# Input projection of a two-layer hybrid decoder: pairs of output tiles by seven half products, and a new order of norm, rope and gate work

## The chip, the cores and the metric

The kernel runs on one core of a Trainium2 chip. The metric is the time of one execution in microseconds (us). A core has five engines that run their own instruction streams and meet at semaphores: TensorE (PE, with its weight loads as PEld), VectorE (DVE), ScalarE (ACT), GpSimd (POOL) and SyncE (SP, which issues most of the DMAs). PE writes only to PSUM, eight banks of 512 fp32 columns; everything else lies in SBUF. All products are fp32.

## What is computed

Two decoder layers, for 512 prompt tokens and 8 sample tokens that share the weights (520 token columns). In each layer

```
pr = project(rms_norm(x, norm1_g), pos, w_in, q_norm_g, k_norm_g)   # x 520 x 1024, w_in 1024 x 3096
x  = x + merge_heads(pr, o_sb, o_ret, o_nsa3, w_out)                # three kinds of attention heads
x  = x + sq_relu_mlp(x, norm2_g, w_up, w_down)                      # 1024 -> 4096 -> 1024
```

The projection's 3096 columns are the queries, keys and values of stick-breaking heads, of retention heads (q, k, v and a gate `r_g`, with rope on q and k), of sparse attention (`n_q` and three pairs of keys and values, with RMS norm and a partial rope on `n_q` and the keys) and 24 columns of mixing gates `n_g` (sigmoid). Keys and values are also outputs of the kernel.

## The kernel before

`program` runs four stages in each layer, each a block whose end all engines wait for: `project`, `stick_breaking_and_retention`, `sparse_attention` and `mix_and_mlp`. Activations lie feature by feature: `xtv` holds the normed x as eight blocks of 128 features x 520 tokens.

**The products of the projection** (lines 540 to 553). Six chunks of 512 columns of `w_in`, in the order `CHUNKS`, each a 2 MB item in a ring of three slots; a chunk has four output tiles of 128 features, so 24 units. A unit is 16 products: two halves of 260 tokens (H), eight blocks of 128 input features each, one weight load and one 260-column product at a time. ACT copies the unit out of PSUM (L644), PE turns it back to token rows by five transposes (`turn_back`, L536), ACT copies those into `proj` (`take_back`, L631), which lies in `big`.

**What else runs in the stage.** On SP the small loads (`small_loads`, L832): 33 transfers, gains, tables, page numbers, that all engines know by one semaphore `small_ready`. On DVE, in this order: the norm of x (L695 to L709, which makes `xtv`), the wait for the small loads (L714), four casts (L715 to L718), five small operations that make the row indices of the gathers (L719 to L723), 16 item sums (L729), squares and sums of the query and key heads (L737 to L739), their roots, norm and rope of the queries by token tile (L750 to L755, rope at L453 to L458), the gates (L760 to L764, two reciprocals each), rope and decay of the retention q and k (L774). On POOL: gathers of 16 items of cached keys and values (`gather_cmp`, L300, in four buffers), each multiplied with position weights (L790) and then summed by DVE; the next gather is issued when the item before is summed. Then norm and rope of the keys (L802 to L808).
PE pools an item (L559) behind each of eight units, maps the pooled items (L564, L567), makes the 24 gate columns (L575, L578, L583), and behind unit 19 it turns all sparse queries and keys in one block (`turn`, L525, ten turns of four or two blocks for five token tiles): these are called q/k turns here. Five more turns, of retention q and k, follow behind the last unit.

**The MLP stage already has the other form** (`mix_and_mlp`, L2034 to L2115, L2270 to L2362). There two output tiles (column halves 0 and 1), two halves of the input blocks (even, odd) and two token halves make a 2 x 2 by 2 x 2 product of blocks. Seven block products, each four 260-column products of PE, give what eight give in the plain form. They need sums and differences of weight blocks (DVE, `weight_sums`, L2276 to L2281, four of 512 columns in each pair), sums of activations (L2291 to L2296, four of 1040 columns, once), copies of partial sums from PSUM in between (ACT, L2207, called snaps) and additions of a partial sum to a copy (DVE, L2301, L2335, L2362, called combines).

Of the kernel before, what the change touches and what calls it, by code (L numbers as in the profile page):

```python
# [10 lines left out]
ALU = mybir.AluOpType  # L11
# [118 lines left out]
class Decoder:  # L130
# [160 lines left out]
    def cmp_buffer(self, i):  # L291

        at = (2080, 3104, 4160, 5184)[i % CMP_BUFS]
        return self.ttf[:, at:at + 1024]
# [165 lines left out]
    def project(self):  # L460
        nc, l, pj = self.nc, self.l, self.proj
        mm_done, fm_ready = self.sem("proj_mm"), self.sem("proj_features_copied")
# [4 lines left out]
        exps, var_ready, root, rs_ready = (self.sem(s) for s in ("gate_exp", "head_var", "head_root", "head_rstd"))  # L467
        n1_var, n1_root, n1_r, xn_ready = self.sem("n1_var"), self.sem("n1_root"), self.sem("n1_r"), self.sem("n1_x")
# [4 lines left out]
        C_ITEMS, C_FROM = 2 * NB, 6  # L473
        c_sum = [self.spare[:, 896 + P * x:896 + P * (x + 1)] for x in range(2)]
        c_pl = self.cmp_buffer(0)[:, 0:512]
# [3 lines left out]


        units = [(c, f) for c in CHUNKS for f in range(4)]
        U, TAIL = len(units), 12
        only_sample = lambda u: units[u][0] == 0 and units[u][1] < 2
        for c in range(6):
            self.freed[c] = ((mm_done, 4 * (c + 1)),) if c + SLOTS <= IT_KW else ()

        fm = lambda u: self.tt[:, units[u][1] if units[u][0] == 0 else u % 2, :]
        ms = self.stat[:, 5:75]
        msv = ms.rearrange("p (t h) -> p t h", t=TILES)
        rs = self.scr[:, 2576:2646]  # L490
        rsv = rs.rearrange("p (t h) -> p t h", t=TILES)
        tmp70 = self.scr[:, 2496:2566]
        sq = self.spare[:, 0:896].rearrange("p (h d) -> p h d", d=HD)
        e_rg = self.scr[:, 0:1280].rearrange("p (t n) -> p t n", t=TILES)
        tq = [self.scr[:, 1280 + 256 * i:1536 + 256 * i] for i in range(4)]
        tail_fm = self.scr[:, 1280:1280 + P]
        tk = [self.scr[:, 2304 + 48 * i:2352 + 48 * i] for i in range(4)]
# [5 lines left out]
        with nc.Block(no_gpsimd_drain=True) as block:  # L503
# [10 lines left out]
            def _(pe):  # L514
                ident = self.c("ident")
                v = 0

                def turn(t, blocks):

                    nonlocal v  # L520
                    n = rows(t)
                    if v >= 2:
                        pe.wait_ge(t_copied, v - 1)
                    for j, c0 in enumerate(blocks):
                        ins = pe.transpose(self.ps[:, 4 + v % 2, j * P:j * P + n], pj[0:n, t, c0:c0 + P],  # L525
                                           ident[0:n, 0:n])
                    ins.then_inc(turned, 1)
                    v += 1

                def turn_back(u):  # L530

                    pe.wait_ge(fm_ready, u + 1)
                    if u >= 1:
                        pe.wait_ge(out_ready, u)
                    for t in range(4 if only_sample(u) else 0, TILES):
                        ins = pe.transpose(self.ps[0:rows(t), 6 + t // 4, (t % 4) * P:(t % 4 + 1) * P],  # L536
                                           fm(u)[:, cols(t)], ident)
                    ins.then_inc(back_done, 1)

                for u, (c, f) in enumerate(units):  # L540
                    if f == 0:
                        self.wait_item(pe, u // 4)
                    w = self.slot(u // 4).rearrange("p (k n) -> p k n", k=KD)
                    if u >= 2:
                        pe.wait_ge(fm_ready, u - 1)
                    for half in range(2):
                        for k in range(KD):
                            if u == 0:
                                pe.wait_ge(xn_ready, KD * half + k + 1)
                            ins = pe.matmul(self.ps[:, 2 * (u % 2) + half, 0:H], w[:, k, f * P:(f + 1) * P],  # L550
                                            self.xtv[:, k, half * H:(half + 1) * H], start=(k == 0),
                                            stop=(k == KD - 1))
                    ins.then_inc(mm_done, 1)
                    if u >= 1:
                        turn_back(u - 1)
                    if C_FROM <= u < C_FROM + C_ITEMS // 2:
                        for i in range(2 * (u - C_FROM), 2 * (u - C_FROM) + 2):
                            pe.wait_ge(c_summed, i + 1)
                            ins = pe.matmul(self.ps[:, 5, i * 32:(i + 1) * 32], c_sum[i % 2], self.c("blk_ind32"), start=True,  # L559
                                            stop=True, skip_group_check=True)  # L560
                            ins.then_inc(c_pooled, 1)
                    if u == C_FROM + C_ITEMS // 2 + 1:
                        pe.wait_ge(c_pool_copied, 1)
                        pe.matmul(self.ps[:, 5, 0:256], self.phi_k[:], c_pl[:, 0:256], start=True, stop=True,  # L564
                                  skip_group_check=True)
                        for half in range(2):
# [1832 lines left out]
```

## Time and profile before

| | |
|---|---|
| median of 3 runs (lowest to highest) | 1884.0 us (1882.71 to 1889.55) |
| the profiled execution, its own time | 1879.55 us |
| its span, first to last instruction | 1877.8 us |
| busy share of the span: PE, PEld, DVE, ACT, POOL | 92%, 74%, 48%, 28%, 29% |
| mean granted TensorE clock | 0.944 of full speed |
| projection, first layer, PE's first product to the next stage | 27.5 to 228.6 us |
| projection, second layer | 949.5 to 1150.2 us |

Times in rows are microseconds from the start of the span unless marked ns. A row of a timeline has its start, how long it lasted, engine, line of the kernel, operation, output and inputs with their shape, how many records it merges, and in brackets how long the engine had been idle before it and what ended that. A product in fp32 has two records on PE. Rows of PE overlap at their ends, so the distance of two starts tells the pace. A row of groups has the records' number, the busy time, the mean of one in ns and the idle time before them. DVE, ACT and POOL rows of less than a microsecond hold some start-up time that the next operation overlaps.

### The profile page before, as it was taken

The page shows a single profiled execution, that of the slowest core. Times are in us where ns is not written, and L with a number is a line of the kernel's source. Part 1 is how long each engine was busy: PE and PEld are TensorE (multiplying, and loading weights), DVE is VectorE, ACT ScalarE, POOL GpSimd, SP SyncE. Part 2 cuts the span into 40 slices and gives each one's busy share as a digit, 9 for nine tenths or more (in the row PEclk, how much of TensorE's full clock was granted, in tenths as well). Part 3 has the DMA queues.
Part 4 walks back from the last instruction along what each step waited for, and adds up shares of the span by engine and source line. Part 5 has one row for each costly group of instructions (what it writes and reads, how often), then busy time and mean ns, then how long its engine had stood idle before and what let it go on. Part 6 is the DMA issues. An engine that isn't in the chain of part 4 may idle for free. (4 is left out here: it accounts for less than half of the span.)

```text
span 1877.8 us, 24981 instructions
## 1 busy us (share of the span) xinstructions
PE 1728.2 (92%) x9202; PEld 1384.3 (74%) x9202; DVE 897.5 (48%) x1721; ACT 517.3 (28%) x1309; POOL 550.8 (29%) x750
## 2 busy tenths in 40 slices
PE   6999877788889999999989998787889899999998
PEld 5888754445678888888878887444548788888887
DVE  4258355863554434343324655568435543444433
ACT  2121344456422201111111223355562211111102
POOL 0466201622122222222307461036112222121223
PEclk7999977989899999999999998798899999999999
DMA  6641041537322222222256214036371222222223
GB/s 215 232 173 46 1 126 71 183 117 246 92 90 90 90 84 72 73 87 90 90 170 218 90 41 106 21 124 236 112 236 46 78 73 75 89 90 90 90 90 136
DMA packets 107961, 210.25 MB, mean 112 GB/s; under 512 B 28160, under 2 KB 37168, under 8 KB 103360
## 3 DMA queue, kind: packets, MB, share of 16 engines
q1 hardware_dynamic: 92976, 141.52, 22.3%
q0 software_dynamic: 13824, 67.12, 10.2%
q8 instruction: 76, 1.25, 0.3%
q14 instruction: 45, 0.37, 0.1%
q10 hardware_dynamic: 1040, 0.00, 0.0%
HBM read 199.93 MB, written 17.06 MB: 116 GB/s over the span
## 5 line engine op out<-in xcount | busy, mean ns | idle before, releaser
L550 PE MATMUL ps<-xt,ring 128*128 128x260 f32 x1536 | 349.4, 386 | 8.8 <-DVE xt L709 8.8
L550 PEld LDWEIGHTS ps<-xt,ring 128*128 128x128 f32 x1536 | 291.0, 192 | 54.2 <-issue 9.9
L2207 ACT ACTIVATE tt<-ps 128x260 f32<-128x260 f32 x108 | 41.8, 387 | 354.9 <-PE ps L2103 236.2
L2207 ACT ACTIVATE scr<-ps 128x260 f32<-128x260 f32 x108 | 41.8, 387 | 354.7 <-PE ps L2103 228.1
L644 ACT ACTIVATE tt<-ps 128x520 f32<-128x520 f32 x48 | 29.0, 603 | 313.7 <-PE ps L550 313.7
L729 DVE TENSOR_REDUCE big<-tt 128x128 f32<-128x1024 f32 x32 | 61.5, 1945 | 108.0 <-POOL tt L790 56.6
L1510 DVE TENSOR_REDUCE small<-ps 128x1 f32<-128x512 f32 (+3 forms) x128 | 56.8, 486 | 89.5 <-PE ps L1354 89.5
L2149 POOL TENSOR_TENSOR x_fm<-x_fm,scr 128x260 f32<-128x260 f32 x60 | 50.7, 845 | 157.8 <-DVE scr L2362 54.2
L2149 POOL TENSOR_TENSOR x_fm<-x_fm,tt 128x260 f32<-128x260 f32 x58 | 47.9, 826 | 164.4 <-DVE tt L2362 71.2
L1369 PEld LDWEIGHTS ps<-cst,xt 128*128 128x128 f32 x328 | 39.1, 153 | 73.9 <-ACT xt L1432 46.5
L2049 PE MATMUL ps<-big,ring 128*128 128x260 f32 x384 | 92.3, 382 | 0.0
L2039 PE MATMUL ps<-big,ring 128*128 128x260 f32 x384 | 92.3, 382 | 0.0
L2069 PE MATMUL ps<-big,ring 128*128 128x260 f32 x384 | 92.0, 382 | 0.0
L1369 PE MATMUL ps<-cst,xt 128*128 128x128 f32 x328 | 65.4, 314 | 28.5 <-ACT xt L1432 19.2
L1422 ACT ACTIVATE xt<-ps,small 128x512 f32<-128x512 f32 (+3 forms) x128 | 67.4, 526 | 69.7 <-DVE small L1510 68.9
L2069 PEld LDWEIGHTS ps<-big,ring 128*128 128x128 f32 x384 | 73.0, 190 | 11.2
L2039 PEld LDWEIGHTS ps<-big,ring 128*128 128x128 f32 x384 | 73.0, 190 | 11.2
L2049 PEld LDWEIGHTS ps<-big,ring 128*128 128x128 f32 x384 | 72.9, 190 | 11.3
L1432 ACT ACTIVATE xt<-xt,small 128x512 f32<-128x512 f32 (+3 forms) x128 | 64.9, 557 | 33.4 <-DVE small L1495 33.4
L1922 POOL TENSOR_TENSOR tt<-ring,tt 128x1024 f32<-128x1024 f32 (+1 forms) x32 | 58.0, 1819 | 52.1 <-DVE scr L1756 38.3
L286 POOL DMA_INDIRECT ring<-in_cache_sb_k,row_i x16 | 15.7, 979 | 150.7 <-POOLq L900 136.7
L2175 POOL TENSOR_TENSOR big<-big 128x260 f32<-128x260 f32 x16 | 11.8, 736 | 161.6 <-ACT big L2212 161.6
(431 smaller groups left out, 3564.6 us busy)
## 6 DMA issues: line engine op xcount, KB each, us to landing
ring<-in_w_up SPq DMA_DIRECT2D x16, 2048.0 KB, 8.3
ring<-in_w_down SPq DMA_DIRECT2D x16, 2048.0 KB, 7.8
ring<-in_w_in SPq DMA_DIRECT2D x15, 2048.0 KB, 10.6
ring<-in_state_win_k SPq DMA_DIRECT2D x2, 2048.0 KB, 8.3
ring<-in_state_win_v SPq DMA_DIRECT2D x2, 2048.0 KB, 10.1
ring<-in_w_out SPq DMA_DIRECT2D x4, 1024.0 KB, 6.2
ring<-in_w_out SPq DMA_DIRECT2D x8, 512.0 KB, 9.0
out_s_win_k<-in_state_win_k SPq DMA_DIRECT2D x2, 2044.0 KB
```

The source lines that it names most:

```text
L550: ins = pe.matmul(self.ps[:, 2 * (u % 2) + half, 0:H], w[:, k, f * P:(f + 1) * P], self.xtv[:, k, half * H:(half + 1) * H], start=(k == 0) ...
L729: dve.tensor_reduce(c_sum[i % 2], self.cmp_buffer(i).rearrange("p (i n) -> p n i", i=8), AXX, ALU.add).then_inc(c_summed, 1)
L1369: ins = pe.transpose(turn_bank(g)[:, b * P:(b + 1) * P], prob[slot(w, g)][:, b * P:(b + 1) * P], self.c("ident"))
L1422: act.activation(pr[:, 0:nk], bank(u, g)[:, 0:nk], ACT.Exp, bias=nmax[slot(u, g)], accum_out=rsum[:, slot(u, g):slot(u, g) + 1]).then_inc( ...
L1432: act.activation(pr, pr, ACT.Copy, scale=rcp[:, k:k + 1]).then_inc(normed, 1)
L1510: dve.tensor_reduce(nmax[slot(u, g)], bank(u, g)[:, 0:(qt + 1) * P], AXX, ALU.max, negate=True).then_inc(nmax_ready, 1)
L1922: pool.tensor_tensor(prod[half][:, 0:n * 256].rearrange("p (i n) -> p i n", i=n), self.slot(IT_K + b)[:, half * 1024:half * 1024 + n * 256 ...
L2039: ins = pe.matmul(bank(u, 0), w[:, lo(k), 0, :], mv[:, lo(k), h0], start=(k == 0), stop=True, skip_group_check=True)
L2049: ins = pe.matmul(bank(u, 1), w[:, hi(k), 0, :], mv[:, hi(k), h0], start=(k == 0), stop=True, skip_group_check=True)
L2069: ins = pe.matmul(bank(u, 0), w[:, hi(k), 1, :], tv[:, 3, k, :], start=False, stop=True, skip_group_check=True)
L2149: pool.tensor_tensor(x, x, t, ALU.add).then_inc(done, 1)
L2207: act.activation(tmp(u, j), bank(u, 0), ACT.Copy).then_inc(done, 1)
```

## The change

It changes `cmp_buffer` and `project`, nothing else.

- **Products.** The first pair of output tiles (p = 0) is computed as before. Pairs 1 to 11 are computed by seven block products of four: in the order in which PE issues them 1, 2, then 4 and 3 of the pair before, then 6, 5, 7. Product 6 of a pair waits for ACT's first snap (`n_1`), three weight sums of DVE (`s_ready`) and, in pair 1, all four sums of x (`t_ready`). Product 4 of a pair waits for the third snap, product 3 for DVE's combine `e22` and the fourth weight sum.
- **DVE** makes four sums of x behind the row indices (so behind the wait for the small loads), and in each pair four weight sums and three combines. Its other work stands in the loop over the pairs, between the fourth weight sum and the combine `e22`: casts in pair 1, four item sums in each of pairs 3 to 6, head sums in 7, roots and two query tiles in 8, three query tiles in 9, rope of three retention tiles in 10, of two in 11 and two gate tiles there; three gate tiles follow behind the loop.
- **ACT** makes three snaps and one plain copy in each pair, and the squares of the heads (before on DVE). **POOL** gets the decay and gate products (before on DVE), behind its keys.
- **q/k turns** come one at a time, three blocks each, between the products of pairs 10 and 11, each behind ACT's copy of the one before.
- **Buffers.** Sums of weights lie in free columns of `proj`, sums of x in `tt` and `scr`, gather buffers in `tt` and the fifth tile of `proj`, eight item sums instead of two; copies out of PSUM use `tt[0:4]`. A pair has half of the PSUM banks; turned-back tiles use bank 3, all side products bank 7.
- A slot of the weight ring is free when product 4 of its second pair and all its sums are done.

The core of the diff:

```diff
         for c in range(6):
-            self.freed[c] = ((mm_done, 4 * (c + 1)),) if c + SLOTS <= IT_KW else ()
+            self.freed[c] = ((m_f, 2 * c + 1), (s_ready, 4 * (2 * c + 1))) if c + SLOTS <= IT_KW else ()
...
+                def p4_p3(p):
+                    w = weights(p)
+                    pe.wait_ge(n_3, p)
+                    for k in range(4):
+                        ins = pe.matmul(bank(p, 0), w[:, hi(k), 1, :], x_sum[3][:, k, :], start=False, stop=True,
+                                        skip_group_check=True)
+                    ins.then_inc(m_f, 1)
+                    pe.wait_ge(e22, p)
+                    pe.wait_ge(s_ready, 4 * p)
+                    for k in range(4):
+                        ins = pe.matmul(bank(p, 2), w_sum[3][:, k, :], self.xtv[:, hi(k), h1], start=False, stop=True,
+                                        skip_group_check=True)
+                    ins.then_inc(m_g, 1)
...
+                for p in range(1, NP):
...
+                    p1(p)
+                    if p in QK_TURNS:
+                        turn_qk()
+                    p2(p)
+                    if p in QK_TURNS:
+                        turn_qk()
...
+                    if p >= 2:
+                        p4_p3(p - 1)
+                    if p in QK_TURNS:
+                        turn_qk()
+                    if POOL_FROM <= p < POOL_FROM + 4:
+                        pool_keys(p - POOL_FROM, 0)
+                    pe.wait_ge(n_1, p)
+                    pe.wait_ge(s_ready, 4 * p - 1)
+                    if p == 1:
+                        pe.wait_ge(t_ready, 4)
+                    for k in range(4):
+                        ins = pe.matmul(bank(p, 0), w_sum[1][:, k, :], x_sum[1][:, k, :], start=False, stop=True,
+                                        skip_group_check=True)
+                    ins.then_inc(m_c, 1)
...
+                    turn_back(2 * p - 2)
...
+                    pe.wait_ge(n_2, p)
+                    for k in range(4):
+                        ins = pe.matmul(bank(p, 0), w_sum[2][:, k, :], x_sum[2][:, k, :], start=False, stop=True,
+                                        skip_group_check=True)
+                    ins.then_inc(m_e, 1)
+                    turn_back(2 * p - 1)
...
+                p4_p3(NP - 1)
+                turn_ret(0)
+                turn_ret(1)
+                turn_back(2 * NP - 2)
+                turn_back(2 * NP - 1)
+                for t in range(2, TILES):
+                    turn_ret(t)
...
                 dve.wait_ge(self.small_ready, self.n_small)
-                dve.tensor_copy(self.ident_b[:], self.c("ident"))
...
                 link(dve.tensor_copy(self.row_f[:], self.pages[:]))
...
+                dve.wait_ge(xn_ready, 2 * KD)
+                x = self.xtv
+                dve.tensor_tensor(x_sum[0], x[:, LO, h1], x[:, LO, h0], ALU.subtract).then_inc(t_ready, 1)
+                dve.wait_ge(t_ready, 1)
+                dve.tensor_tensor(x_sum[1], x[:, HI, h1], x_sum[0], ALU.subtract).then_inc(t_ready, 1)
+                sums_123(1)
+                dve.tensor_tensor(x_sum[2], x[:, HI, h1], x[:, LO, h1], ALU.subtract).then_inc(t_ready, 1)
+                dve.wait_ge(t_ready, 2)
+                dve.tensor_tensor(x_sum[3], x[:, HI, h0], x_sum[1], ALU.subtract).then_inc(t_ready, 1)
+                for p in range(1, NP + 1):
+                    if p < NP:
+                        dve.wait_ge(m_b, p)
+                        dve.wait_ge(n_1, p)
+                        combine(p, 2 * p, h0, 1, e11)
+                    if p >= 2:
+                        dve.wait_ge(m_g, p - 1)
+                        combine(p - 1, 2 * p - 2, h1, 2, e12)
+                    if p < NP:
+                        sum_4(p)
...
+                    if SUM_FROM <= p < SUM_FROM + 4:
+                        sum_items(p - SUM_FROM)
+                    if p == SQUARES_AT:
+                        head_sums()
+                    if p == NORM_AT:
+                        head_roots()
+                        queries(0)
+                        queries(1)
...
+                    if p == 11:
+                        for t in range(3, TILES):
+                            ret_rope(t)
+                        make_gates(0)
+                        make_gates(1)
+                    if p < NP:
+                        dve.wait_ge(m_e, p)
+                        dve.wait_ge(n_3, p)
+                        combine(p, 2 * p + 1, h1, 2, e22)
+                    if p + 1 < NP:
+                        sums_123(p + 1)
+                for t in range(2, TILES):
+                    make_gates(t)
```

## Rows read from the trace of the kernel before

**Rows 1.** Timeline of PE, the projection of the first layer.
```profile
43.70 0.71 PE L536 MATMUL ps<-cst,tt 128*128 128x128 f32 x5
44.25 7.18 PE L550 MATMUL ps<-xt,ring 128*128 128x260 f32 x32
51.26 0.71 PE L536 MATMUL ps<-cst,tt 128*128 128x128 f32 x5
...
187.25 0.82 PE L525 MATMUL ps<-cst,big 128*128 128x128 f32 x6
...
193.49 7.28 PE L550 MATMUL ps<-xt,ring 128*128 128x260 f32 x32
...
222.42 0.71 PE L536 MATMUL ps<-cst,tt 128*128 128x128 f32 x5
```
**Rows 2.** Busy time of a stretch of the MLP stage (stretch, length, engines with records, clock).
```profile
601.10:737.86 136.76, 136.76 (x625) 118.56 (x624) 57.07 (x113) 22.39 (x61) 30.87 (x41) 1.00 0.26 92
```
**Rows 3.** Timeline of DVE, start of the projection, first and second layer.
```profile
51.36 0.23 DVE L715 CAST ident_b<-cst 128x128 bf16<-128x128 f32 x1 [16.63 <-DMA g<-in_norm_g]
...
51.87 0.17 DVE L719 CAST row_f<-pages 128x8 f32<-128x8 int32 x1
...
52.69 0.15 DVE L723 TENSOR_SCALAR row<-row 128x1 f32<-128x1 f32 x1
...
971.07 0.23 DVE L715 CAST ident_b<-cst 128x128 bf16<-128x128 f32 x1 [14.33 <-DMA g<-in_norm_g]
```
**Rows 4.** Sums on DVE in the MLP stage: a group of x sums, then weight sums.
```profile
L2291 DVE TENSOR_TENSOR tt<-xt 128x1040 f32<-128x1040 f32 x1 | 1.2, 1236 | 0.0
...
601.65 0.68 DVE L2276 TENSOR_TENSOR tt<-ring 128x512 f32<-128x512 f32 x1
...
603.57 0.69 DVE L2281 TENSOR_TENSOR tt<-ring,tt 128x512 f32<-128x512 f32 x1
```
**Rows 5.** Timeline of PE, second layer, behind the first two units.
```profile
965.28 0.71 PE L536 MATMUL ps<-cst,tt 128*128 128x128 f32 x5
```
**Rows 6.** Busy time and granted clock from PE's first product (columns as rows 2).
```profile
27.50:31.90 4.40, 4.40 (x11) 3.51 (x12) 4.29 (x12) 0.00 (x0) 0.00 (x0) 0.52 0.41 87
```
**Rows 7.** Timeline of all engines in the MLP stage, DVE and POOL.
```profile
511.00 0.43 DVE L2347 TENSOR_TENSOR big<-big 128x260 f32<-128x260 f32 x1
511.11 2.90 POOL L2170 TENSOR_TENSOR sq_sum<-sq_sum,big 128x520 f32<-128x520 f32 x2 [2.74 <-ACT big L2253]
511.35 1.51 DVE L2349 TENSOR_TENSOR big<-big 128x260 f32<-128x260 f32 x1
```
**Rows 8.** Items: POOL's gathers in its timeline, DVE's item sums as a group.
```profile
80.08 0.97 POOL L300 DMA_INDIRECT tt<-in_cache_cmp_k,row_i  x1 [0.16 <-issue]
...
83.60 0.97 POOL L300 DMA_INDIRECT tt<-in_cache_cmp_k,row_i  x1 [0.16 <-issue]
...
L729 DVE TENSOR_REDUCE big<-tt 128x128 f32<-128x1024 f32 x32 | 61.5, 1945 | 108.0 <-POOL tt L790 56.6
```
**Rows 9.** Queries on DVE (first of tiles 0, 1), keys on POOL (first, last).
```profile
151.73 0.69 DVE L750 TENSOR_TENSOR big<-big,scr 128x512 f32<-128x512 f32 x1
...
154.93 0.70 DVE L750 TENSOR_TENSOR big<-big,scr 128x512 f32<-128x512 f32 x1
...
151.78 0.91 POOL L802 TENSOR_TENSOR big<-big,scr 128x128 f32<-128x128 f32 x1 [23.55 <-DVE scr L743]
...
192.66 0.17 POOL L808 COPY scr<-scr 8x1 f32<-8x1 f32 x1
```
**Rows 10.** Rope (group) and a gate tile on DVE; ACT's last copies of the stage.
```profile
L454 DVE TENSOR_TENSOR scr<-big,cst 128x256 f32<-128x256 f32 x4 | 1.7, 420 | 0.0
...
167.92 0.27 DVE L760 TENSOR_SCALAR scr<-scr 128x256 f32<-128x256 f32 x1
...
170.31 0.42 DVE L764 TENSOR_TENSOR big<-big,scr 128x256 f32<-128x256 f32 x1
...
226.85 1.35 ACT L611 ACTIVATE tt<-ps 128x512 f32<-128x512 f32 x3 [0.33 <-PE ps L525]
```

More of the change, by code:

```diff
@@ L493, in project @@
[L493 to L497, printed above, removed]
+        tmp70 = self.scr[:, 2656:2726]
+        sq_q = [pj[:, 2 * x, 1024:1536].rearrange("p (h d) -> p h d", d=HD) for x in range(2)]
+        sq_k = [pj[:, 2 * x + 1, 1024:1408].rearrange("p (h d) -> p h d", d=HD) for x in range(2)]
@@ L499, in kview @@
+        e_rg = [self.slot(4)[:, 256 * t:256 * (t + 1)] for t in range(TILES)]
+        tq = [self.scr[:, 2080 + 64 * i:2144 + 64 * i] for i in range(4)]
+        t_ret = [self.spare[:, 256 * i:256 * (i + 1)] for i in range(4)]
+        tail_fm = self.scr[:, 2336:2336 + P]
+        tk = [self.scr[:, 2464 + 48 * i:2512 + 48 * i] for i in range(4)]
         def kview(t, n):
@@ L535, in turn_back, with pool_keys @@
                     for t in range(4 if only_sample(u) else 0, TILES):
-                        ins = pe.transpose(self.ps[0:rows(t), 6 + t // 4, (t % 4) * P:(t % 4 + 1) * P],
-                                           fm(u)[:, cols(t)], ident)
+                        dst = self.ps[:, 3, t * P:(t + 1) * P] if t < 4 else sample_bank(u)
+                        ins = pe.transpose(dst, fm(u)[:, cols(t)], ident)
                     ins.then_inc(back_done, 1)
[L540 to L545, printed above, removed]
+                def pool_keys(n, step):
+                    for i in range(4 * n + 2 * step, 4 * n + 2 * step + 2):
+                        pe.wait_ge(c_summed, i + 1)
+                        if i == 0:
+                            pe.wait_ge(tail_read, 2)
+                        if i == NB:
+                            pe.wait_ge(c_pool_copied, 1)
+                        at = P + 32 * (i % NB)
+                        pe.matmul(self.ps[:, 7, at:at + 32], c_sum[i % 8], self.c("blk_ind32"), start=True, stop=True,
+                                  skip_group_check=True).then_inc(c_pooled, 1)
@@ L546, in _ @@
+                self.wait_item(pe, 0)
+                w = weights(0)
+                for x in range(2):
                     for half in range(2):
                         for k in range(KD):
-                            if u == 0:
+                            if x == 0:
                                 pe.wait_ge(xn_ready, KD * half + k + 1)
-                            ins = pe.matmul(self.ps[:, 2 * (u % 2) + half, 0:H], w[:, k, f * P:(f + 1) * P],
-                                            self.xtv[:, k, half * H:(half + 1) * H], start=(k == 0),
-                                            stop=(k == KD - 1))
@@ L553, in _ @@
[L553 to L561, printed above, removed]
@@ L685, in _ @@
+                    if p == SQUARES_AT:
+                        head_squares(4)
+                    if p == GATES_AT:
+                        for t in range(2, TILES):
+                            gate_exps(t)
+                for t in range(2, TILES):
+                    copy_ret(t)
             @block.vector
@@ L777, in _ @@
+                for t in range(2, TILES):
+                    make_gates(t)
             @block.gpsimd
```

433 lines of the change are left out of this document (292 added, 141 removed).

## Prediction

> **What bounds the kernel now.** Read first the table above: TensorE (PE) is busy for 92% of the span, no other engine for half of it. An average tells nothing of one stage, so read PE's timeline of the projection next [rows 1]: an output tile is 16 products (32 records) from 44.25 to 51.26 us, so 7.01/16 = 0.438 us a product, then five turning transposes in 0.55 (43.70 to 44.25), then the next tile with no idle time. PE stands still only in the block of q/k turns (187.25 to 193.49) and behind the last product at 222.42. So PE's own work sets the time of this stage, and fewer products are time saved as long as nothing else becomes late. That seven-product pairs can run without a gap is seen in the MLP stage: 136.76 us, 136.76 of them busy, for 624 records, 0.438 us a product again [rows 2]. There VectorE (DVE) has 57 us of work in 137. In the projection it also has item sums, norms, ropes and gates, which are now put between the links that PE waits for. So the last view to read is DVE beside POOL.
>
> **The change, step by step, for one layer.** *Products.* Eleven of twelve pairs need 28 instead of 32: 44 x 0.438 = **-19.3 us**.
>
> *q/k turns.* 30 transposes took 6.24 us with their waits; six take 0.82, so 30 take 4.1, and spread over pairs 10 and 11 their waits lie beside products: **-2.1**.
>
> *The start.* After the plain pair (ends 43.70) PE can do only products 1 and 2 of pair 1, to 43.70 + 8 x 0.438 = 47.2. Product 6 needs the x sums and three weight sums. DVE makes them in program order behind the wait for all small loads, and that wait ends at 51.36 on a DMA [rows 3]; today nothing urgent stands behind it. Then come the row indices (51.87 to 52.69 + 0.15, 0.97), four x sums of the MLP stage's form at 1.24 (4.9) and three weight sums (601.65 to 603.57, 1.92) [rows 4]: 51.36 + 7.8 = 59.2. PE waits **12.0 us**. Second layer: the plain pair ends 965.28 [rows 5], products end 968.8, the loads land at 971.07 [rows 3], sums are ready at 978.9: **10.1 us**. I find nothing to hide this. The bounds are 11 and 13: all durations are of the same shapes.
>
> *The clock after that wait.* From its start at 27.50 PE ran 4.4 us at a granted clock of 0.52, mostly the 1.2 of its two levels (1.2 and 2.4 GHz), behind idle time [rows 6]; that loses 4.4 x 0.48 = 2.1 us. I take **+2.1** (bounds 0 and 4, if it falls for longer).
>
> *Pairs 3 to 5, item sums.* PE's path in a pair is 12.3 us of products, 1.1 of turns and about 0.4 of four small item products (0.11 each, as a transpose): 13.8. DVE must in the same time do three combines (0.43 each, the 260-column row of [rows 7]), four weight sums (2.5) and four item reduces at 1.95 [rows 8]: 11.6. That would fit. But POOL makes an item every 3.52 us (gather to gather, 80.08 to 83.60), and it issues the next gather only when the item before has been summed, so it is two items ahead when DVE arrives: 1.95 + 3.52 + 3.52 + 1.95 = 10.9 instead of 7.8, and DVE's path is 14.7. The weight sums, too, read two SBUF operands while POOL's product of 3.52 - 0.97 - 0.16 = 2.4 us runs. What that costs is in the MLP stage: the same 260-column operation took 0.43 alone and 1.51 when a POOL operation had started before it [rows 7]. Two such meetings in a pair at half a POOL product, 1.2 each, make 17.1, so 3.3 more than PE's path. I take 3 for pairs 4 and 5 and half for pair 3, which DVE enters idle; pair 6 has no gathers left to wait for: **+7.5**. Bounds: 0 (11.6 fits) and 17 (three pairs, both meetings whole). The Trainium skill has the meeting as a rule (SBUF — State Buffer, section "SBUF: two separate sides"): a DVE operation with two SBUF inputs and a GpSimd operation take a shared port pair for the whole instruction, and the later one waits. To the letter it would give the upper bound here, and more where short operations meet (the fourth rival); by the rows I stay at 7.5.
>
> *Pairs 7 to 9.* Squares, roots and queries: three tiles of queries at 3.2 [rows 9] less the 0.4 of a dropped copy, plus 3.8 of sums and combines, make 12.2 against 13.4 on PE; the five squares' sums less. Nothing, with 1 us to spare; if that cover is gone, each us late is one lost.
>
> *Pair 11.* Behind product 3 of pair 10 DVE has a combine and a sum (1.0), two ropes of six operations at 0.42 (5.0), two gate tiles (167.92 to 170.31, so 2.4 each) and the combine that product 3 of pair 11 needs (0.4): 11.2 [rows 10]. PE has products 6, 5, 7, 4 (7.0) and turns (1.1), and no next pair in between: **+3.2** (bounds 0 and 8: the last q/k turn needs POOL's keys, 40.9 us for five tiles [rows 9], which come due about there).
>
> *The end.* Today the stage ends 226.85 + 1.35 - 222.42 = 5.8 us behind the last product's tile [rows 1, 10]. Then it will be a combine (0.4), three gate tiles (7.2) and POOL's 256-column product, a quarter of 2.4 (0.6): 8.2, and the next stage waits for all engines: **+2.5**. PE idles there, so the next stage may begin at the low clock: 0 to 2.1, **+1**.
>
> *The rest.* ACT's copies of partial sums have the MLP stage's form, where they opened no gap; PE's next four products (1.75) hide each, and a later one would stop PE by as much. Squares move to ACT (28% busy), the decay and gate products to POOL, behind its keys and ahead of the last turns. SP's loads are issued in the old order; a weight slot is freed about half a pair later, some three pairs before its next use. The gathers stay right behind the row indices. All of these are taken at 0; the pieces of the bounds above hold them.
>
> **Sum.** First layer -19.3 - 2.1 + 12.0 + 2.1 + 7.5 + 3.2 + 2.5 + 1.0 = +6.9; second, with 10.1, +5.0. So +11.9: the profiled execution (1879.55: 1877.8 of span and 1.75 around it) would become 1891.5. It lies 4.5 under the median of the runs; on the median of 1884.0 the forecast is **1896 us**. 0.5%, about what a measurement of this kernel can tell from no change, is 9.4 us.
>
> **The rivals.** *DVE and POOL do not meet, and items come in time.* Then pairs 3 to 5 cost nothing: 11.9 - 15 = -3, **1881 us**, not slower. It decides at a DVE path of 13.8 us in a pair; without POOL's pace and the meetings it is 11.6. For it speaks that queries beside POOL's keys held 3.2 us a tile; against it the 1.51 above. 0.25.
> *All of DVE's late work hides*: pair 11 and the clocks as well (6.4 + 6.2 less): -16, **1868**. Only the start is left. Against it: pair 11's sum has no gap to put 3.2 us in. 0.10.
> *POOL's keys become late.* Last needed some 45 us behind their start, they take 41 today; beside fuller DVE work a third more (13.6) leaves 10 on PE's path in each layer: +32, **1916**. 0.17.
> *Each operation shuts the other engine out for its whole length.* A tile of keys is 24 POOL operations, 40.9/120 = 0.34 each; if each of a tile's eight query operations waited for one, a tile would take 5.9, pair 9 21.5 instead of 13.4, pair 8 some 3 more, and the keys some 10: +21 a layer, **1938**. The row says 3.2 for a tile, so 0.04. This is the page's rule above to the letter; the trace agrees with it for a long POOL operation and not for the many short ones.
> That the products are not saved can be left out: the loop issues seven groups of four.
>
> **How the numbers follow.** The forecast's case has 0.40, its own range 1888 to 1905 (bounds of the start and the clock, 1 to 5 us in each of pairs 4 and 5); 0.04 is for what I do not see. Faster by over 0.5% (under 1874.6): the second rival and some of the first's tail, 0.15. Within: most of the first rival and the forecast's lower quarter, 0.35. Slower: the rest, 0.50. The range reaches from near the second rival to the third, 1870 to 1918; it leaves out a tenth on each side.
>
> **What would show it.** PE's timeline: a wait of 12 us ahead of pair 1's product 6 in the first layer, 10 in the second, released by DVE, and a granted clock near 0.5 behind it; waits of 2 to 4 us ahead of product 3 or 6 in pairs 4 to 6, released by DVE's combine or sums, with weight sums over 1 us long; none in pairs 7 to 9; 3 us ahead of the last product 3; DVE's reciprocals and POOL last in the stage; 1360 records of 260 columns instead of 1536. Wrong it is if DVE's wait for the small loads ends much earlier, if the weight sums stay at 0.7 beside POOL, or if a wait stands on POOL's keys in pair 11.

## The result, and the profile after

The changed kernel takes **1918.8 us** (median of 4 runs, 1916.1 to 1920.4); beside it the kernel before took 1884.8 (1882.7 to 1889.6). The ratio is 1.0175 (95% interval 1.0151 to 1.0200): slower by 34 us. The forecast was 1896 with a range of 1870 to 1918, so the direction was right, and the price 23 us too small.

Execution against execution, from the first product of a stage to the first product of the next (us):

| stretch | before | after | change | forecast |
|---|---|---|---|---|
| projection, first layer | 201.1 | 217.3 | +16.2 | +5.9 |
| rest of the first layer | 720.9 | 723.9 | +3.0 | +1.0 |
| projection, second layer | 200.7 | 214.5 | +13.8 | +4.0 |
| rest of the second layer | 716.9 | 720.0 | +3.1 | +1.0 |
| finish | 10.8 | 12.9 | +2.1 | 0 |
| span | 1877.8 | 1916.1 | +38.3 | +11.9 |

Around the span lie 4.3 us instead of 1.75. The page says where to look: products of line 669 (product 6) now stand behind most of PE's new idle time, and DVE's busy share rose from 48% to 52%, POOL's from 29% to 31%.

```profile
PE 1717.6 (90%) x9026; PEld 1369.6 (71%) x9026; DVE 988.3 (52%) x1863; ACT 537.5 (28%) x1387; POOL 590.0 (31%) x770
...
L669 PE MATMUL ps<-tt,big 128*128 128x260 f32 x176 | 53.6, 457 | 43.4 <-DVE scr L981 22.9
```

PE's timeline of the first layer's projection answers to [rows 1]. In brackets stands the idle time ahead of a group and what ended it.

```profile
43.08 1.92 PE L602 MATMUL ps<-xt,ring 128*128 128x260 f32 x8
...
58.83 3.81 PE L669 MATMUL ps<-tt,big 128*128 128x260 f32 x8 [12.07 <-DVE scr L981]
62.42 2.99 PE L675 MATMUL ps<-tt,big 128*128 128x260 f32 x8
65.25 0.71 PE L584 MATMUL ps<-cst,tt 128*128 128x128 f32 x5
...
103.61 2.02 PE L623 MATMUL ps<-xt,big 128*128 128x260 f32 x8 [0.77 <-DVE tt L918]
...
109.26 3.53 PE L669 MATMUL ps<-tt,big 128*128 128x260 f32 x8 [3.27 <-DVE big L907]
112.62 1.92 PE L675 MATMUL ps<-tt,big 128*128 128x260 f32 x8
...
127.34 1.99 PE L669 MATMUL ps<-tt,big 128*128 128x260 f32 x8 [2.12 <-DVE big L907]
...
147.72 3.81 PE L669 MATMUL ps<-tt,big 128*128 128x260 f32 x8 [5.53 <-DVE big L907]
151.32 2.92 PE L675 MATMUL ps<-tt,big 128*128 128x260 f32 x8
154.07 0.71 PE L584 MATMUL ps<-cst,tt 128*128 128x128 f32 x5
...
230.11 0.32 PE L551 MATMUL ps<-cst,big 8*128 8x8 f32 x3 [1.73 <-POOL scr L1057]
...
234.40 3.04 PE L623 MATMUL ps<-xt,big 128*128 128x260 f32 x8 [2.02 <-DVE tt L918]
...
244.85 0.61 PE L1165 MATMUL ps<-sb_neg_b,ident_b 128*128 128x128 bf16 x8 [1.89 <-PEq L524]
245.39 4.12 PE L1170 MATMUL ps<-tt 64*128 64x512 f32 x16
```

PE waits in three places: 12 us at the start of pair 1, 2 to 5.5 us ahead of product 6 in pairs 4 to 6, and at the end. From one group's start to the next, four products take 1.75 to 1.83 us at the full clock; the two groups behind the first long wait take 3.59 and 2.83, 2.8 us more than two such groups. In the first 7 us behind that wait the granted clock is 0.60, and behind the wait of 5.53 us in pair 6 it is 0.56 (columns as in [rows 2]; ahead of the clock the busy time of the engines asked for, here PE alone). Behind the wait of 2.12 us in pair 5 it stays at 1.00 (127.34 to 131.00).

```profile
59.00:66.00 7.00, 7.00 (x22) 0.60 0.84 331
...
147.72:154.07 6.35, 6.35 (x16) 0.56 0.23 86
```

DVE's timeline answers to [rows 3, 4]: first the end of its wait for the small loads, then the sums behind it, as forecast.

```profile
51.02 0.17 DVE L892 CAST row_f<-pages 128x8 f32<-128x8 int32 x1 [16.22 <-DMA g<-in_norm_g]
...
52.02 1.24 DVE L975 TENSOR_TENSOR tt<-xt 128x1040 f32<-128x1040 f32 x1
...
57.45 1.23 DVE L981 TENSOR_TENSOR scr<-xt,tt 128x1040 f32<-128x1040 f32 x1
```

In pairs 4 to 6 PE waits for DVE's three weight sums (lines 904, 905, 907), which DVE makes at the end of its pair before, that is in its pairs 3 to 5, beside POOL's item products (line 1039). DVE:

```profile
103.46 1.88 DVE L904 TENSOR_TENSOR big<-ring 128x512 f32<-128x512 f32 x1
105.26 0.68 DVE L905 TENSOR_TENSOR big<-ring 128x512 f32<-128x512 f32 x1
105.86 3.25 DVE L907 TENSOR_TENSOR big<-big,ring 128x512 f32<-128x512 f32 x1
...
142.04 5.53 DVE L907 TENSOR_TENSOR big<-big,ring 128x512 f32<-128x512 f32 x1
```

POOL in the same stretches:

```profile
102.42 2.36 POOL L1039 TENSOR_TENSOR tt<-tt,pos_k 128x1024 f32<-128x1024 f32 x1
104.94 1.25 POOL L300 DMA_INDIRECT big<-in_cache_cmp_k,row_i  x1 [0.16 <-issue]
106.20 2.36 POOL L1039 TENSOR_TENSOR tt<-tt,pos_k 128x1024 f32<-128x1024 f32 x1
112.46 0.97 POOL L300 DMA_INDIRECT tt<-in_cache_cmp_v,row_i  x1 [3.91 <-DVE big L928]
...
142.38 4.63 POOL L1039 TENSOR_TENSOR tt<-tt,pos_v 128x1024 f32<-128x1024 f32 x2
```

The first sum ends 0.6 us behind the product that ends at 104.78; the second fits into the gap that the gather leaves; the third, whose record even begins 0.34 us ahead of the next product, ends 0.55 us behind it. So the three take 5.65 us, from 103.46 to 109.11, where they take 2.0 alone (0.68 each). At 142.04, at the end of DVE's pair 5, no gather is left to stand between two products, and the third sum waits for both: 5.53. Behind the first such group POOL in its turn waits 3.91 us for DVE (the gather at 112.46).

### The profile page after: what moved, and what is told of

Same layout as the page of the kernel before. It is cut to its first block and busy times, and to the rows that moved or that the text cites. A ratio compares the mean times of both kernels' runs of the same rounds, so it can differ in the third digit from the quotient of the medians.

```text
span 1916.1 us, 25013 instructions
## 1 busy us (share of the span) xinstructions
PE 1717.6 (90%) x9026; PEld 1369.6 (71%) x9026; DVE 988.3 (52%) x1863; ACT 537.5 (28%) x1387; POOL 590.0 (31%) x770
## 5 line engine op out<-in xcount | busy, mean ns | idle before, releaser
L2467 ACT ACTIVATE tt<-ps 128x260 f32<-128x260 f32 x108 | 41.8, 387 | 354.5 <-PE ps L2363 236.2
L669 PE MATMUL ps<-tt,big 128*128 128x260 f32 x176 | 53.6, 457 | 43.4 <-DVE scr L981 22.9
L669 PEld LDWEIGHTS ps<-tt,big 128*128 128x128 f32 x176 | 38.8, 228 | 51.4 <-issue 44.6
L763 ACT ACTIVATE tt<-ps 128x260 f32<-128x260 f32 x66 | 25.4, 385 | 164.1 <-PE ps L669 118.6
L918 DVE TENSOR_TENSOR tt<-tt,ps 128x260 f32<-128x260 f32 x60 | 24.7, 419 | 77.3 <-PE ps L623 37.4
L286 POOL DMA_INDIRECT ring<-in_cache_sb_k,row_i x16 | 15.7, 978 | 148.7 <-POOLq L1160 134.9
## 6 DMA issues: line engine op xcount, KB each, us to landing
ring<-in_state_win_v SPq DMA_DIRECT2D x2, 2048.0 KB, 10.1
```

The source lines that it names most:

```text
L669: ins = pe.matmul(bank(p, 0), w_sum[1][:, k, :], x_sum[1][:, k, :], start=False, stop=True, skip_group_check=True)
L763: act.activation(fm(u)[:, h], bank(p, 0), ACT.Copy, scale=q_scale(p)).then_inc(done, 1)
L2467: act.activation(tmp(u, j), bank(u, 0), ACT.Copy).then_inc(done, 1)
```

## The experiments

All ten stand in one table: median (range), ratio to the kernel before with its interval, and from PE's timeline of the first layer, in one profiled execution of each, three lengths, each from one pair's product 1 to another's: pair 1; pairs 4 to 7, which hold all waits on items and their sums; and pair 11 with the end, up to the next stage's first product. The kernel before, run beside each, had a median of 1885.3 us beside e1 to e4, 1884.9 beside e5 to e7 and 1888.1 beside e8 to e10, so between these groups the ratios tell more than the medians. The edits below are in short form, not word for word. e4 and e6 leave out the weighting of 896 of an item's 1024 columns: they measure time only.

| kernel | us | ratio | pair 1 | pairs 4, 5, 6, 7 | pair 11, end |
|---|---|---|---|---|---|
| changed | 1918.8 (1916.1–1920.4) | 1.0175 (1.0151–1.0200) | 25.0 | 20.2, 16.5, 23.2, 14.3 | 30.6 |
| e1 x sums first | 1892.8 (1890.2–1896.1) | 1.0044 (1.0026–1.0062) | 11.0 | 20.5, 16.4, 21.9, 14.3 | 29.6 |
| e7 PE kept busy | 1914.0 (1907.9–1920.5) | 1.0168 (1.0136–1.0201) | 20.6 | 18.6, 19.8, 20.4, 14.3 | 31.4 |
| e4 short product | 1882.8 (1879.9–1885.2) | 0.9989 (0.9971–1.0006) | 23.3 | 14.2, 14.3, 14.3, 14.3 | 31.4 |
| e2 eight pieces | 1914.7 (1913.8–1918.2) | 1.0160 (1.0126–1.0194) | 22.9 | 18.8, 21.0, 17.3, 15.1 | 29.6 |
| e6 fills | 1887.0 (1883.0–1892.6) | 1.0018 (1.0001–1.0035) | 23.2 | 15.1, 14.5, 14.5, 16.0 | 31.3 |
| e5 items early | 1904.5 (1902.0–1907.0) | 1.0111 (1.0082–1.0140) | 22.9 | 21.6, 15.2, 16.6, 14.3 | 29.6 |
| e9 items split | 1894.8 (1889.7–1898.7) | 1.0041 (1.0023–1.0059) | 22.9 | 14.2, 15.6, 17.1, 15.6 | 29.6 |
| e3 gates late | 1917.8 (1911.5–1922.3) | 1.0186 (1.0147–1.0225) | 22.9 | 21.7, 15.1, 22.9, 14.3 | 29.6 |
| e8 gates in idle time | 1908.8 (1905.7–1910.3) | 1.0108 (1.0074–1.0142) | 22.9 | 18.6, 19.8, 20.8, 14.3 | 26.9 |
| e10 three together | 1866.5 (1862.3–1869.7) | 0.9881 (0.9847–0.9916) | 10.9 | 14.2, 15.7, 18.1, 14.7 | 27.8 |

### The start: e1 and e7

```diff
+dve.wait_ge(first weights); x sums; sums_123(1); x sums
 dve.wait_ge(self.tables_ready, 16)
 dve.wait_ge(self.small_ready, self.n_small)
 ... row indices
-x sums; sums_123(1); x sums
```

> DVE's four x sums and the three weight sums of pair 1 stand ahead of its wait for the small loads (behind a wait for the first weights alone). Theory (the start's wait is DVE's place in the queue): DVE stands idle for 16.2 us before that wait ends, so the 7.8 us of sums fit into it; the waits of 12.1 and 10.8 us ahead of pair 1's product 6 go, and with them the slow clock behind each (2.9 us): 28.7 us less than the changed kernel, 1890 us, if pairs 3 to 6 wait as before. They may wait up to 5 us a layer more, because PE then reaches pair 3 some 14 us earlier while the item gathers still land at 74 us: 1890 to 1900. Rival (the weights or the x sums' inputs are late themselves): the wait only changes its releaser, 1915 or more.

Measured: 26.0 us less, 14.0 of them in pair 1 of the first layer and 11.1 in that of the second (23.02 to 11.93). DVE's timeline shows the sums in what was idle time, and the wait behind them:

```profile
35.13 1.24 DVE L968 TENSOR_TENSOR tt<-xt 128x1040 f32<-128x1040 f32 x1
...
40.52 1.24 DVE L974 TENSOR_TENSOR scr<-xt,tt 128x1040 f32<-128x1040 f32 x1
50.59 0.17 DVE L977 CAST row_f<-pages 128x8 f32<-128x8 int32 x1 [8.84 <-DMA g<-in_norm_g]
```

So the start's wait was DVE's place in the queue; 0.96 us of it is left ahead of a turn, which needs a combine that still stands behind the small loads. (In the other runs with this wait pair 1 takes 22.9 to 23.3 us and the wait ahead of product 6 is 9.8 to 11.4: the loads land up to 2.3 us earlier against PE than in the profiled run of the changed kernel.)

```diff
+if p == 1:  # five times product 2, into ps[:, 7]
+    for _ in range(5): 4 x pe.matmul(...)
 pe.wait_ge(n_1, p); pe.wait_ge(s_ready, 4 * p - 1)
```

> PE makes product 2 of pair 1 five times more (20 products, 8.8 us), into a bank that nothing uses yet, within its wait for the sums. Theory (the wait itself ends when it did, but the clock behind it was low because PE had stood still): the next two groups of products take 1.75 us each instead of 3.6 and 2.8, 2.9 us less a layer, 1913 us. Rival (the clock behind a wait of 2 to 3 us falls as well, or the low clock has another cause): 1919 us. If the extra products themselves run at the low clock, they take longer than the wait, and the time rises.

The next groups did run at the full clock (granted clock 1.00 from 59 to 66 us, 0.60 before):

```profile
47.95 8.93 PE L668 MATMUL ps<-xt,ring 128*128 128x260 f32 x40
58.64 1.99 PE L675 MATMUL ps<-tt,big 128*128 128x260 f32 x8 [1.76 <-DVE scr L987]
60.47 1.92 PE L681 MATMUL ps<-tt,big 128*128 128x260 f32 x8
```
```profile
59.00:66.00 7.00, 7.00 (x39) 1.00 0.76 318
```

In the second layer pair 1 fell from 23.0 to 20.3, so the low clock cost 2.8 us there. The whole time doesn't tell the two kernels apart: the ranges overlap, and the ratios are 1.0168 and 1.0175; e7 also lacks a gap of some 3 us at the finish, far behind these products (see below, under "The rest"). The low clock followed PE's standing still, it is no property of these products.

### Pairs 4 to 7: e4, e2, e6, e5, e9

Meeting or pace? My sum had added both. e4 and e2 change POOL's product:

```diff
-pool.tensor_tensor(part, part, pos8[:]...)                 # 1024 columns
+pool.tensor_tensor(part[:, 0:1], part[:, 0:1], pos8[:, 0:1]...)   # e4: 128 columns
+for q in range(8): pool.tensor_tensor(part[:, q:q+1], ...)        # e2: 8 x 128
```

> POOL multiplies only the first 128 of an item's 1024 columns by the position weights and leaves the other 896 out; gathers, sums and all waits stay. So POOL's operation is as short as one piece, and its pace is 1.4 instead of 3.5 us an item. Both theories of pairs 3 to 6 (meeting, pace) give the upper bound of what can be had there: the waits of 16 us a layer go, 1887 us. A third (DVE's own sums and combines are too long for a pair) leaves waits of over 1 us ahead of product 6 in pairs 4 and 5. Beside the kernel with eight pieces it tells what POOL's pace alone is worth: no difference by the meeting, most of the gain by the pace.

> POOL's item product of 1024 columns (2.36 us) becomes eight of 128 columns. Theory (a weight sum waits for the whole POOL operation beside it): a sum then waits for one piece, about 0.3 us, so the long sums of 1.9, 3.3 and 5.5 us fall to about 1.0, the waits ahead of product 6 in pairs 4 to 6 (3.3, 2.1, 5.5 us) fall under 1 us each and the slow clock behind them goes: 8 to 12 us less a layer, 1895 to 1903 us. Rival (POOL's pace, two items ahead, sets these waits): the eight pieces make an item no shorter, rather 0.5 us longer by their starts, so the waits stay or grow: 1919 to 1930 us.

e4: pairs 4 to 7 take 57.0 us instead of 74.1, with no wait; 36 us less in all. So that is the price of the product in this place, and DVE's own work fits into a pair.
e2 did not come as its theory had it: 4 us less instead of 16 to 24, and 1.0160 is within the interval of 1.0175. Small pieces don't let DVE in after each: DVE's first sum still took 2.46 us, nearly to the end of a train of pieces that itself took 3.77 us where a train alone takes 3.34. And the item now took 3.34 + 0.97 + 0.16 = 4.5 us, so that waits on the pace (2.7 and 2.9 us ahead of product 3) took the place of most of the waits ahead of product 6. First DVE's sum, then POOL's train:

```profile
104.16 2.46 DVE L904 TENSOR_TENSOR big<-ring 128x512 f32<-128x512 f32 x1
```
```profile
103.16 3.77 POOL L1040 TENSOR_TENSOR tt<-tt,pos_k 128x128 f32<-128x128 f32 x8
```

e6 keeps the pace and takes the meeting away:

```diff
-pool.tensor_tensor(part, part, pos8[:]...)
+for _ in range(2): link(pool.memset(item columns 128 to 1024, 0.0))
+pool.tensor_tensor(part[:, 0:1], part[:, 0:1], pos8[:, 0:1]...)
```

> POOL's product of 2.36 us is cut to its first 128 columns (0.46 us), and two fills with zeros of the other 896 columns (0.87 us each, they read nothing) stand ahead of it; so 896 of 1024 columns of each item are left out of the result, POOL's pace stays at some 3.6 us an item, and a weight sum of DVE can meet only the short product, if a fill doesn't shut it out. Theory A (meeting): the sums take 0.7 to 1.2 us, the waits ahead of product 6 go, what is left is the 0.8 us ahead of product 3: 1886 to 1893 us. Theory B (pace): DVE is as late as before, less the 1 to 3 us of its own long sums: waits of 1 to 3 us in pairs 4 to 6 stay, 1895 to 1905 us. If the sums are as long beside the fills as beside the products, a fill shuts DVE out too, the time is that of the changed kernel, and the run decides nothing between them.

An item takes 3.43 us of POOL (96.79 to 100.22), against 3.52, and yet the sums take 0.69 beside the fills, and 0.95 beside the short product. DVE, then POOL:

```profile
102.27 0.69 DVE L904 TENSOR_TENSOR big<-ring 128x512 f32<-128x512 f32 x1
...
103.48 0.95 DVE L907 TENSOR_TENSOR big<-big,ring 128x512 f32<-128x512 f32 x1
```
```profile
96.79 0.98 POOL L300 DMA_INDIRECT tt<-in_cache_cmp_k,row_i  x1
...
100.22 0.98 POOL L300 DMA_INDIRECT tt<-in_cache_cmp_k,row_i  x1
101.21 1.76 POOL L1040 MEMSET tt<- 128x896 f32 x2
103.05 0.83 POOL L1041 TENSOR_TENSOR tt<-tt,pos_k 128x128 f32<-128x128 f32 x1
```

Pairs 4 to 7 take 60.0 us: the pace alone costs 60.0 - 57.0 = 3 us in the first layer (2.2 in the second), the meeting with what follows from it the other 14. That decides for the meeting. What makes it so dear is told by the two runs that leave every product in place and move only DVE's item sums.

```diff
-if SUM_FROM <= p < SUM_FROM + 4: sum_items(4 items)
+sum_items({2: 0-1, 3: 2-5, 4: 6-9, 5: 10-13, 6: 14-15})    # e5, same place in the pair
```

> Items 0 and 1 are summed in pair 2, as soon as POOL has weighted them (76.8 and 79.3 us), items 2 to 5 in pair 3, and so on to 14 and 15 in pair 6, instead of four items in each of pairs 3 to 6. Nothing else changes, the products and the sums still meet. Theory A (a weight sum that meets a product costs PE that product's length, wherever it stands): the waits ahead of product 6 in pairs 4 to 6 stay at 2 to 5 us, 1910 to 1919 us. Theory B (DVE itself is late, because POOL stood still for 15 us until DVE took its first item at pair 3, and from then on gives an item only each 3.5 us; a met sum hurts only where DVE is late already): POOL is two items further at each pair, DVE comes to its sums some 7 us earlier, and the meetings hide: no wait over 1 us in pairs 4 to 6, 1885 to 1890 us.

```diff
 sum_4(p); ... sum_items(2 of the 4)                         # e9
 combine e22; sums_123(p + 1)
+sum_items(the other 2)
```

> Of the four items that DVE sums in each of pairs 3 to 6, two stay behind the fourth weight sum, and two move behind the three weight sums of the next pair. POOL's products, their length and their number stay, so the sums meet them as before. Theory A (each meeting costs PE the product's length): waits of 2 to 5 us ahead of product 6 stay, 1905 to 1919 us. Theory C (a circle: a met sum makes DVE late, POOL then waits 3.9 us for DVE, so its next product falls on the next sums; a sum hurts because it stands behind four item sums): the three sums now start as soon as product 7 has freed their buffers, 8.1 us before PE needs them, and 2 us of sums with 3.8 us of meetings fit: no wait over 1 us ahead of product 6, DVE's path of 11.6 + 3.8 us is some 1.6 us over PE's 13.8 a pair: 1885 to 1897 us.

e5 fits neither of its theories: 14 us less, 6.5 and 6.2 of them in pair 6 of the two layers. POOL gained two items, but stood still for DVE for 7.4 us in DVE's pair 3 and met the sums for pairs 4 and 5 as before; only its last products in a row came earlier against the sums for pair 6, which then waited for one instead of two. DVE, then POOL:

```profile
138.29 2.94 DVE L904 TENSOR_TENSOR big<-ring 128x512 f32<-128x512 f32 x1
```
```profile
133.68 4.68 POOL L1038 TENSOR_TENSOR tt<-tt,pos_v 128x1024 f32<-128x1024 f32 x2
138.31 2.36 POOL L1038 TENSOR_TENSOR big<-big,pos_v 128x1024 f32<-128x1024 f32 x1
```

e9 gives 24 us back, though the sums of pair 4 are shut out nearly as long:

```profile
97.27 0.73 DVE L904 TENSOR_TENSOR big<-ring 128x512 f32<-128x512 f32 x1
97.92 3.26 DVE L905 TENSOR_TENSOR big<-ring 128x512 f32<-128x512 f32 x1
101.11 0.68 DVE L907 TENSOR_TENSOR big<-big,ring 128x512 f32<-128x512 f32 x1
```

The 3.26 is there, but counted from pair 4's product 1 (at 96.78 here, at 97.41 in the changed kernel) the group runs from 0.5 to 5.0 us instead of from 6.0 to 11.7, and PE asks for it at about 8.6 (product 6 would have begun at 105.99). e5 has the same once more: the sums for pair 3, there behind two item sums, meet two products (1.82 us at 80.58, 3.26 at 82.92), and PE's pair 3 takes 13.6 us as in every run. So in these runs a meeting costs PE only where DVE comes to its sums late, behind four item sums; with two items ahead of them most of it lies beside PE's products. Pairs 5 and 6 still wait 0.5 and 1.9 us on line 907 (15.6 and 17.1 instead of 14.3), where DVE's path with its meetings is longer than PE's.

### The end: e3 and e8

```diff
-(pair 11) make_gates(0); make_gates(1); combine e22
+(after pair 11's weight sums) make_gates(0)
+(pair 11) combine e22
+e3: make_gates(1) to (4) behind the last combine
+e8: make_gates(1), (2) here, (3), (4) behind the last combine
```

> Gate tile 0 moves to DVE's idle stretch of 3.0 us behind the weight sums of pair 11, gate tile 1 behind the last combine. Theory (the gates ahead of pair 11's combine hold PE's product 3, and DVE stands idle for 3.1 us afterwards): the wait of 2.0 us ahead of product 3 and the slow clock behind it go, and DVE's gates end 3 to 4 us earlier: 3 to 4 us less a layer, 1911 to 1913 us. Rival (DVE's work in a row sets the end, whatever its order): the gap goes, the stage ends when it did, 1919 us. A wait of 1.7 us on POOL's keys ahead of the last q/k turn stays in both.

> Gate tile 0 stands in DVE's idle stretch of pair 11 again, tiles 1 and 2 now between pair 11's combine and the very last combine, for which DVE waited 4.8 us in the run with late gates; only tiles 3 and 4 come behind it. Theory (that run won nothing because four gate tiles stood behind the last combine, which waits for PE's last product; 4 x 2.2 us of DVE then set the end): two tiles fewer behind it bring the next stage 4 us earlier, to where ACT's copies of the last turns end: 4 to 5 us less a layer, 1909 to 1911 us. Rival (the end hangs on POOL's decay and gate products or on ACT's copies): 1915 to 1919 us.

e3: the wait ahead of the last product 3 went, and nothing was won (1917.8; the ratios are 1.0186 and 1.0175). PE then idles 5.03 us ahead of the next stage instead of 1.89, because DVE stood 4.81 us in front of the last combine, with four gate tiles behind it:

```profile
232.64 0.43 DVE L918 TENSOR_TENSOR tt<-tt,ps 128x260 f32<-128x260 f32 x1 [4.81 <-PE ps L623]
```
```profile
242.50 1.01 PE L1165 MATMUL ps<-sb_neg_b,ident_b 128*128 128x128 bf16 x8 [5.03 <-PEq L524]
```

e8 fills that idle time: 10.0 us less than the changed kernel, 3.7 and 2.8 of them in the stretch of pair 11 and the end (first and second layer), and 1.7 in each of the stages that follow: PE's idle time ahead of them falls to 0.60, and their first long group runs at the full clock (2.43 instead of 4.12 us):

```profile
238.73 0.61 PE L1168 MATMUL ps<-sb_neg_b,ident_b 128*128 128x128 bf16 x8 [0.60 <-PEq L524]
239.27 2.43 PE L1173 MATMUL ps<-tt 64*128 64x512 f32 x16
```

### Together: e10

> The three changes together: x sums ahead of the small loads, items split, gates in DVE's idle time. If each takes its own wait away: 26 us (start, measured) + 22 to 34 (items) + 8 to 10 (end) less than the changed kernel: 1850 to 1863 us, faster than the kernel before. Against it: with the early start PE reaches pair 3 some 14 us earlier while the gathers land at 74 us as before, so POOL's 14.1 us for four items of a pair, against PE's 13.8, has no lead to lose; if that counts, 5 to 10 us a layer are given back, 1865 to 1880 us.

**1866.5 us**, 1.2% faster than the kernel before: pairs by seven products pay once DVE's queue is laid out for them. The three gains measured one by one add up to 26.0 + 24.0 + 10.0 = 60; together they gave 52. The time lies just inside the second of the two cases expected, 1865 to 1880. Part of the 8 us is missing at the end: PE waits 2.63 and 2.64 us for POOL's keys in the two layers, against 1.63 and 1.76 in e8, and the products behind that wait are slow, so that the second layer's stretch of pair 11 and the end takes 29.5 us, where e8 has 27.1. Waits that are left in the first layer:

```profile
106.52 1.99 PE L669 MATMUL ps<-tt,big 128*128 128x260 f32 x8 [0.50 <-DVE big L899]
...
123.62 3.27 PE L669 MATMUL ps<-tt,big 128*128 128x260 f32 x8 [1.94 <-DVE big L899]
...
206.28 0.46 PE L551 MATMUL ps<-cst,big 8*128 8x8 f32 x3 [2.63 <-POOL scr L1062]
```

## Why the prediction was right or wrong

**Products, q/k turns.** Right. PE's records fell by 176 (9202 to 9026), 88 a layer, as many as from 1536 to 1360; no gap is left between groups where nothing is late, and e10 shows the gain when the waits go: 189.4 us for the first layer's projection against 201.1.

**The start.** Right in its mechanism: 12.0 forecast, 12.07 measured; 10.1 forecast, 10.82 measured. That the first agrees to 0.1 us is luck: in the first layer of seven other runs with this wait it is 9.75 to 11.43. "I find nothing to hide this" held for the order as it stood; e1 found 16 us of idle DVE time ahead of the same wait. **The clock after it** 2.1 forecast, 2.8 measured. Pair 1 cost 25.02 - 11.02 = 14.0 us more than in e1 in the first layer, against 14.1 forecast.

**Pairs 3 to 5, item sums.** This is the step that failed: +7.5 forecast; against e4, 17.2 us in the first layer (74.1 - 57.0) and 16.8 in the second. That is some 19 of the 26.4 us that the span lies over its forecast. Who waits for whom was right; the meeting of DVE's sums with POOL's products was mis-sized, and so was what comes behind it.
- *The meeting* was priced at half a product, twice a pair: 2.4 us. It took (1.88 - 0.68) + (3.25 - 0.68) = 3.8, the second one a whole product, and 6.0 in DVE's pair 5. The half was a reading of [rows 7] that stopped short: that row shows a wait to the end of a POOL operation as well, for 511.35 + 1.51 = 512.86 lies 0.3 us behind the end of the first of the two, 511.11 + 1.45. It cost less than that operation's whole length because DVE came to it when it had already begun.
- *The pace* was about right. By the sum it alone makes DVE's path 14.7 us, 0.9 over PE's, some 2.3 in two and a half pairs; e6 has 3.0 and 2.2. So the miss is the meeting: 14 us a layer for the 5 that are left of 7.5.
- *Where it falls.* For DVE's pairs 3 to 6, whose sums PE waits for in its pairs 4 to 7, 1.5, 3, 3 and 0 were forecast; against e4 they cost 6.0, 2.3, 8.9 and 0.0 in the first layer. That pair 6 costs nothing was right. But the gathers run out at the end of DVE's pair 5, and there their absence does harm: without a gather between two products there is no gap for a sum, and PE has its longest wait, 5.53.
- *The clock* was priced behind the start's wait and not behind these, though it was the forecast's own argument: 1.6 us behind the wait of 3.27, 2.8 behind that of 5.53.

The upper bound that I wrote down, 17 (both meetings whole), has the measured size, in part by luck: it was 5.7 in each of three pairs, and no slow clock was in it. The Trainium skill's rule (SBUF — State Buffer, section "SBUF: two separate sides") leads to that bound, and I stayed at 7.5 by one row of the MLP stage [rows 7], where a short DVE operation took 1.51 instead of 0.43 beside two POOL operations of 1.45 each, and by halving what it would say for a long one. The Trainium skill adds there that a DVE operation with two SBUF inputs is locked out only by a GpSimd operation that reads SBUF; e6 agrees (0.69 beside a fill that reads nothing). That the other one is shut out "for the whole instruction" is borne out by 3.25 and 5.53. That the one that starts first wins is not what the records show: in both cases the sum's record begins 0.34 us ahead of the product's, and the sum ends behind it. The fourth rival, which took the rule to many short operations and made 1938 of it, did not come: pairs 8 and 9 have no gap.

**Pairs 7 to 9.** Right, nothing.

**Pair 11 and the end.** +3.2 and +2.5 forecast; 1.73 + 2.02 of waits and 1.1 of low clock = 4.8 ahead of and at product 3, and 7.6 instead of 6.2 behind the last product's end, so +1.4. The sum is right within a microsecond, its picture was not: I took pair 11's gates and the end's gates for two costs, and e3 shows one queue: what leaves the first place comes back in the second. The wait on POOL's keys, named as a sign against the forecast, is there with 1.73 us, far from the 10 of the third rival. In the second layer it is 2.65, with 1.7 of low clock behind it, and there PE does not wait for the gates and the combine at all. **The next stage's clock** +1 forecast; its first long group took 4.12 us, against 2.43 in e8 without the wait: 1.7. That is the larger part of what the rest of each layer took more.

**The rest.** The finish's 2.1 us are a gap of 2.9 us ("issue" in the chain that ended last) in its transposes. In the profiled executions of nine of the ten experiments it stands behind the same 12 records of line 403, 3.0 to 3.3 us long, so it belongs to the program and not to chance; only e7, which has 20 products more on PE, is without it, and that is part of e7's 4.8 us. Its cause stays open.

**The rivals.** The first ("do not meet", 1881) is nearly what e6 makes, where only the short products meet the sums: 1887. It named what decides, whether they meet; I had them meet, at too small a price. That the time came near the third rival's 1916 is chance: PE waited 1.7 and 2.7 us for the keys, not 10.

## What to carry to other kernels

A cheaper algorithm on the bounding engine moves work into another engine's queue; what counted here is not whether that work fits into the stage (DVE was busy for 143 of the first projection's 217 us), but how late in its queue the operation stands that the bounding engine asks for next. Put such operations first, ahead of waits that they don't need and of work with slack. Where operations of two engines shut each other out, as DVE's two-input sums and POOL's products do here, price a meeting at the other's whole operation, look for places where that engine has no gap between two of them, and look for a slow clock behind each wait in the path, not only behind the first.

## What the runs showed of the hardware that I had not expected

- Two fills on POOL (1.76 us) beside a two-input DVE operation cost it nothing (0.69 us); a product of 2.36 us beside it made it 3.25 us long.
- Cutting a POOL operation into eight did not let DVE in after the first piece: 2.46 us of a 3.77 us train.
- Nor does being there first help DVE much: a sum whose record begins 0.34 us ahead of POOL's product, or one that waits while one product ends and the next begins, comes behind both (3.25, 5.53 us).
- DVE's item sums (one input, 1024 columns) are not held up by a product: in e5 one that begins at 136.09 takes 1.95 us, while POOL's products run without a gap from 133.68 to 140.67. A one-input operation of DVE with a scalar was held up: a gate's addition of 256 columns took 1.20 us in the changed kernel at 230.92, beside POOL's decay products, and 0.28 at 237.91.
